# The RG-LRU's gate products as three products of split fp32r operands, in a streaming encoder trunk

**Profiler page.** The page is one execution under the profiler, slowest core; times in us unless marked ns, Lnnn a source line. Parts: engine busy times, 40 slices in busy tenths (PEclk is TensorE's granted clock), DMA queues, the critical chain, the costliest instruction groups (busy, mean ns, idle before and its releaser), DMA issues.

```text
span 1646.9 us, 27655 instructions
## 1 busy us (share of the span) xinstructions
PE 1583.6 (96%) x10590; PEld 1530.0 (93%) x10590; DVE 701.0 (43%) x1202; ACT 616.0 (37%) x1100; POOL 25.5 (2%) x31
## 2 busy tenths in 40 slices
PE   7999999989999999999999999998799999999996
PEld 6999999989999989998988999998699999999996
DVE  7444454442248773334544542341633333232334
ACT  6222322222237772234454542133551341431522
POOL 1000000000000000000000000000200000000001
PEclk9999999999999999999999999999799999999999
DMA  4645444412222322231431422432022222222221
GB/s 136 153 126 136 130 116 116 129 52 68 76 71 58 86 67 65 74 96 53 119 93 51 118 67 77 143 100 64 26 76 77 70 80 68 75 76 77 76 78 64
DMA packets 255669, 143.40 MB, mean 87 GB/s; under 512 B 7654, under 2 KB 252071, under 8 KB 255612
## 3 DMA queue, kind: packets, MB, share of 16 engines
q1 hardware_dynamic: 255620, 142.72, 30.7%
HBM read 129.86 MB, written 12.84 MB: 87 GB/s over the span
## 4 chain that ended last, share of the span: by engine, by line
PE 85%; DVE 7%; ACT 4%; issue 3%; DMA 1%; DVEq 0%; ACTq 0%; POOL 0%; SPq 0%
PE psum L540 72%; PE psum L674 2%; PE psum L638 2%; PE psum L806 1%; PE psum L643 1%; DVE arena L1404 1%; PE psum L669 1%; PE psum L849 1%; DVE arena L1644 1%; ACT arena L1171 1%; PE psum L654 1%; DVE arena L1792 1%; PE psum L606 1%; PE psum L617 1%; PE psum L844 1%
## 5 line engine op out<-in xcount | busy, mean ns | idle before, releaser
L540 PE MATMUL psum<-XH,w_hi 128*128 128x320 f32 x1936 | 610.8, 315 | 3.8 <-ACT arena L1161 1.8
L540 PE MATMUL psum<-XH,w_lo 128*128 128x320 f32 x1936 | 600.2, 310 | 0.0
L540 PE MATMUL psum<-XL,w_hi 128*128 128x320 f32 x1936 | 599.9, 310 | 0.0
L540 PEld LDWEIGHTS psum<-XH,w_hi 128*128 128x128 f32 x1936 | 365.5, 189 | 11.8 <-DVE w_lo L1386 5.3
L540 PEld LDWEIGHTS psum<-XL,w_hi 128*128 128x128 f32 x1936 | 365.5, 189 | 0.8
L540 PEld LDWEIGHTS psum<-XH,w_lo 128*128 128x128 f32 x1936 | 365.1, 189 | 0.0
L1386 DVE TENSOR_TENSOR w_lo<-w_raw,w_hi 128x1024 fp32r<-128x1024 f32 x185 | 226.3, 1223 | 299.1 <-ACT w_hi L1001 298.4
L540 PE MATMUL psum<-YH,w_hi 128*128 128x320 f32 x1024 | 318.2, 311 | 3.0 <-DVE YL L1777 2.0
L1001 ACT CAST w_hi<-w_raw 128x1024 fp32r<-128x1024 f32 x185 | 193.4, 1046 | 335.0 <-PE psum L540 305.7
L540 PE MATMUL psum<-YL,w_hi 128*128 128x320 f32 x1024 | 317.6, 310 | 0.0
L540 PE MATMUL psum<-YH,w_lo 128*128 128x320 f32 x1024 | 317.4, 310 | 0.0
(11 more groups left out here) (226 smaller groups left out, 1282.3 us busy)
## 6 DMA issues: line engine op xcount, KB each, us to landing
w_raw<-in_w_in_dram SPq DMA_DIRECT2D x88, 512.0 KB, 3.7
w_raw<-in_w_up_dram SPq DMA_DIRECT2D x32, 512.0 KB, 4.0
w_raw<-in_w_down_dram SPq DMA_DIRECT2D x32, 512.0 KB, 3.8
w_raw<-in_w_branch_dram SPq DMA_DIRECT2D x24, 512.0 KB, 3.9
arena<-in_cache_fox_k_dram SPq DMA_DIRECT2D x8, 1024.0 KB
arena<-in_cache_fox_v_dram SPq DMA_DIRECT2D x8, 1024.0 KB
out_dram<-arena SPq DMA_DIRECT2D x16, 256.0 KB, 2.5
arena<-in_state_gla_dram SPq DMA_DIRECT2D x4, 1024.0 KB, 5.4
```

Of the source, the lines that this page charges most:

```text
L540: mm = pe.matmul(Z[h][:, 0:HT], w[s][:, k, :], x[:, k, h * HT:(h + 1) * HT], start=(k == 0 and i == 0), stop=(k == KT - 1 and i == 2))
```

**Old kernel.**

| what | value |
|---|---|
| median of 3 runs | 1651.39 us |
| span of the profiled execution | 1646.9 us |
| busy: TensorE matmul / VectorE / ScalarE | 1583.6 (96%) / 701.0 (43%) / 616.0 (37%) us |
| chain that ended last | PE 85%, DVE 7%, ACT 4% |
| L1386, VectorE subtraction of 128x1024 (low part of weights) | 1223 ns each |
| L1824, VectorE subtraction of 128x320 (low part of an activation) | 492 ns each |
| L732, the gate products | 64 matmul records, from 482.5 to 602.7 us |
| granted TensorE clock, 482 to 601 us | 1.00 |

**Reference program.**

```python
xc, conv_new = causal_conv(lx, conv_buf, p['lru_conv_w'], p['lru_conv_b'])
...
xb = x.reshape(B, T, LRU_BLOCKS, LRU_BLOCK_DIM)          # x is xc
r = jax.nn.sigmoid(einsum('btni,nij->btnj', xb, w_a).reshape(B, T, W) + b_a)
i = jax.nn.sigmoid(einsum('btni,nij->btnj', xb, w_x).reshape(B, T, W) + b_x)
log_a = LRU_C * r * log_sigmoid(lam)
a = exp(log_a)
mult = sqrt(-expm1(2.0 * log_a))
u = mult * i * x
u = u.at[:, 0].add(a[:, 0] * h0)
h = scan over t of h = a * h + u                          # per channel
y_lru = gelu(lg) * h
```

**Patch.** The gate weights and the convolved input are split into a high and a low part, kept in new tiles (WGH, WGL, XGH, XGL). ScalarE makes the high parts behind the `hi` of the window's end, VectorE makes the low parts ahead of the recurrence's scan, and TensorE makes three products where it made one. The load of the next gate weights waits for the low parts, no longer for the products.

```diff
+        A_LG = -(-(A0 + 2 * P + 13 * T + XPW + 1 + D) // 8) * 8
+        XGH, XGL = (nc.alloc_sbuf_tensor_at(name, [P, T], F32R, ...) ...)
+        WGH, WGL = (nc.alloc_sbuf_tensor_at(name, [P, 2, P], F32R, ...) ...)
...
                 if not first:
-                    sp.wait_ge(g_mm, n.v)
+                    sp.wait_ge(xg_lo_done, n.v)
...
             def lru_gates(n):
-                pe.wait_ge(xc_ready, (n + 1).v)
-                pe.wait_ge(wg_in, (n * 32 + 32).v)
+                pe.wait_ge(xg_lo_done, (n + 1).v)
                 if n.terms or n.c > 0:
                     pe.wait_ge(r_act, n.v)
                 for i in range(2):
                     for h in range(2):
-                        mm = pe.matmul(bank[2 + 2 * i + h][:, 0:HT], WG[:, i, :], XC[:, h * HT:(h + 1) * HT],
-                                       start=True, stop=True)
+                        for j, (w, x) in enumerate(((WGH, XGH), (WGH, XGL), (WGL, XGH))):
+                            mm = pe.matmul(bank[2 + 2 * i + h][:, 0:HT], w[:, i, :], x[:, h * HT:(h + 1) * HT],
+                                           start=(j == 0), stop=(j == 2))
                 mm.then_inc(g_mm, 1)
...
                     act.activation(GQ[:, :], LG[:, :], ACT.Square, scale=GELU_B ** 0.5).then_inc(ge_sq, 1)
                     hi(b + 3, 1 - s)
+                    act.wait_ge(wg_in, (n * 32 + 32).v)
+                    act.copy(WGH[:, :, :], WG[:, :, :])
+                    act.wait_ge(xc_ready, (n + 1).v)
+                    act.copy(XGH[:, :], XC[:, :]).then_inc(xg_hi_done, 1)
                 if lag:
                     act.wait_ge(h_ready, n.v)
...
                     step(dve.scalar_tensor_tensor(out=UU[:, :], in0=UU[:, :], scalar=0.5, in1=MM[:, :], op0=ALU.mult, op1=ALU.mult))
-
+                if cur:
+                    dve.wait_ge(xg_hi_done, (n + 1).v)
+                    dve.tensor_tensor(WGL[:, :, :], WG[:, :, :], WGH[:, :, :].bitcast(F32), ALU.subtract)
+                    dve.tensor_tensor(XGL[:, :], XC[:, :], XGH[:, :].bitcast(F32), ALU.subtract).then_inc(xg_lo_done, 1)
+                if lag:
                     h0 = col[:, at(m), R_H0:R_H0 + NB].rearrange("p a b -> p (a b)").unsqueeze(2)
```

More of the change, by code:

```diff
@@ L187, in build @@
         arena = sb("arena", [P, ARENA])
+        arena_at = nc.sbuf_base - 4 * ARENA
         def carve(start, *shapes):
@@ L242, in build @@
             "wg_in xc_ready g_mm rx_act r_act a_act m_dve m_act h_ready yl_hi yl_done")
+        xg_hi_done, xg_lo_done = sems("xg_hi_done xg_lo_done")
         ge_sq, ge_dve, ge_act, ge_out, last_dve, last_pe, last_sb = sems(
@@ L277, in build @@
         XPS = XP[:, CONV_W - 1 + TP:XPW].rearrange("p (b t) -> p b t", b=NB)
+        A_LG = -(-(A0 + 2 * P + 13 * T + XPW + 1 + D) // 8) * 8
+        XGH, XGL = (nc.alloc_sbuf_tensor_at(name, [P, T], F32R, offset=arena_at + 4 * (A_LG + i * T))
+                    for i, name in enumerate(("xg_hi", "xg_lo")))
+        WGH, WGL = (nc.alloc_sbuf_tensor_at(name, [P, 2, P], F32R, offset=arena_at + 4 * (A_LG + 2 * T + i * 2 * P))
+                    for i, name in enumerate(("wg_hi", "wg_lo")))
+        assert A_LG + 2 * T + 4 * P <= ARENA
         (QG, KG, KTl, ZG, BC, E1, E2, E3, KEM, VT2, VN, QGB, S0, SA, OS, RG, GU, SG) = carve(
```

**Estimate beforehand.** The prediction took a ring through VectorE and ScalarE to bound each RG-LRU window; seven windows (8.8 us) plus perhaps 1 us at the first handover, less 0.4 us from the last gates, gave +9.4 us: 1660.8 us, range 1657.0 to 1666.0.

**Effect.** The edit cost 0.54% of the run time.

The changed kernel takes 1659.73 us (median of 5 runs, 1658.54 to 1659.93), the kernel before 1651.03 us beside it: slower by 8.7 us, ratio 1.0054 (95% interval 1.0042 to 1.0067).

What follows compares the result with a forecast made beforehand.

Steps and rivals of the forecast that it cites:

- closed ring of VectorE and ScalarE steps: RG-LRU window: convolution, UU, fix-up and scan, YH's cast, gates' tanh, exp, back to convolution; said to close the 17.26 us window.
- TensorE was not the limit: RG-LRU windows: 96 products, 13.9 us, and gates, about 2.2 us, fit in 17.26 us; shorter gates save slack only.
- The cost per window: VectorE between UU and the fix-up: two subtractions, 0.4 and 0.8 us, going on 1.25 us later; seven windows give 8.8 us.
- The first handover: Start of the stage: the high parts come behind a later `hi`, adding perhaps 1 us.
- The last gates: End of the stage: the last block's gates on TensorE give back 0.4 us.
- The gates' wait: TensorE's gates wait for the low parts, 2.1 us longer than before, absorbed by TensorE's slack and the longer window.
- The clock: TensorE: longer pauses might lower its granted clock, 1.00 before, for a larger loss; no size or separate chance given.
- The sum: Whole kernel: +9.4 us, nothing behind the stage returning it; chance of slower 0.92, the same 0.04, faster 0.04.

**Why the prediction was right.**

**The main cause.** The change lost 8.7 us because its two subtractions lie on VectorE between a recurrence's input (UU) and its scan, on a closed ring of VectorE and ScalarE steps that sets the length of each RG-LRU window (the work on one block of 128 channels). Scan to scan it went from 17.25 to 18.29 us. With the subtractions kept but plain fp32 gates that do not wait for them, it stayed at 18.29 us and the kernel stayed 7.4 us slower; with the subtractions left out but the casts and the twelve products kept, it was 17.25 us again and the kernel 2.3 us faster than before; with only the smaller subtraction left out it was 17.95 us.

**TensorE was not the limit, as foreseen.** The prediction read 96% busy as an average, added up 96 products and the gates to 16.1 us, and saw that a window lasts 17.26 us. (96 products at the 0.14 us that it names are 13.4 us, not 13.9; at the trace's mean spacing of 0.147 us they are 14.1, and the sum is 16.3, still under 17.26.) With three split products on operands that lay ready, the gates took 1.83 us instead of 2.17 and no window became shorter.

**The cost per window was sized a little high.** The prediction said 1.25 us: 0.1 of waiting for the high parts and two subtractions at 0.4 and 0.8 us, one after the other. It was 1.04 us. The high parts ended 0.09 us behind UU, within the pause that VectorE made behind UU anyway (0.16 us before, 0.12 after), so waiting for them added nothing; and on VectorE the first subtraction and the second, then the second and the next step, start 0.35 and 0.73 us apart although they last 0.42 and 0.82 us. Seven windows gave 7.3 us, not 8.8.

**The first handover**, ahead of the first scan, was put at 1 us because the high parts come later there. VectorE did wait for them there, 1.87 us. The first scan came 2.20 us later, relative to the stage's start, of which 1.04 is the ordinary window, so 1.16 us. This is a net figure: a wait of 1.24 us of ScalarE for weights, which the kernel before has there, is gone. With plain fp32 gates that wait for no low part the first scan came 0.77 us sooner.

**The last gates** were to give back 0.4 us. Nothing came back: the seventh scan and the last are 14.55 us apart before and 14.54 after, and from the last scan to VectorE's last step it is 3.98 and 3.99 us.

**The gates' wait** was put at 2.1 us more than before, to be absorbed. It was 2.0 us for four of the eight blocks and 1.06 us for the first two and the two that follow a fall of the clock. TensorE's slack did absorb it, except where the clock fell.

**The clock.** The prediction named it as a risk outside the sum. It came in part: behind two of the four waits of 2.0 us the granted clock fell to 0.50, the lower level of 1.2 GHz, for about 3 us, and products stood 0.27 us apart instead of 0.15. TensorE's next result reached ScalarE later, ScalarE made the high parts later, and VectorE waited 0.37 us for them; these two windows lasted 18.54 us, 0.49 us in all. With gates that wait for no low part the clock stayed at 1.00 in all six windows.

**The sum.** 6 windows at 1.04 us (6.25), 2.20 up to the first scan and 0.49 for the clock make 8.94 us, and the stage grew by 8.95. The prediction's 9.4 us were 8.8 + 1.0 - 0.4. The total was near partly by luck, as errors of both signs met: the window was too dear by 0.2 us each, the first handover too cheap by 0.16, the last gates were credited with a gain that did not come, and the clock's half microsecond was missing.

**A step behind the prediction that failed.** I held that TensorE's slack would also take gates that start later still. With the subtractions on GpSimd they started 3.0 us behind the high parts instead of 1.25 (537.53 to 538.78 in the changed kernel), ScalarE's tanh waited about 1.5 us for them in each window, the window grew to 20.3 us and the kernel took 1671.44 us.

**What to carry to other kernels.**

When several engines hand work round in a loop, measure the period of one instruction (here the scan) and follow which step releases the next, all the way round; a step inserted there costs its full spacing in every turn, whatever the busiest engine is, while a saving beside the ring is worth next to nothing (0.3 us per window of TensorE here). Before moving such a step to an idle engine, count the slack of the second way round that it opens, and what it does to the engine that it leaves: an overlapping GpSimd subtraction took back 0.32 of the 0.34 us saved. A wait that looks the same in one window may differ in the next: here the gates waited 2.0 us or 1.06, and the clock fell only behind two of the longer ones. To tell a step's cost from what it triggers, run the step without its use and the use without the step.

**What the runs showed of the hardware.**

GpSimd and VectorE slowed each other. A 128x640 subtraction on VectorE took 1.14 us instead of 0.82 where it began (536.74) before GpSimd's 128x256 one had ended (537.19); that one took 1.04 us, against 0.74 in the first window, where VectorE stood idle as it began. A copy of 8 columns on VectorE, 0.16 us otherwise, took 1.43 us in seven windows and ended (545.67) with GpSimd's 128x640 subtraction (545.64); the copy of one column just ahead of it took 0.14 us as ever. The Trainium skill, "SBUF — State Buffer", section "Who interferes with whom", says: "A DVE instruction with two SBUF inputs contends with a GpSimd instruction that reads SBUF". The two subtractions agree, with the numbers just given. Of VectorE's two-port modes, which a copy can enter, the same section of the Trainium skill says that whoever issues first has the shared ports for the whole instruction and the other is blocked. The copy of 8 columns fits that, as it ended with GpSimd's instruction; that it ran in such a mode no run shows.

On GpSimd the subtraction to fp32r took 0.80 us for 256 columns, against 0.42 us on VectorE. For 640 columns it took 2.11 us in the seven windows in which VectorE was at work beside it and 1.53 us in the first, where VectorE ran nothing, against 0.82 us on VectorE.

TensorE's granted clock fell to its lower level behind each of the eight waits of 2.3 to 2.8 us that the gates had with both subtractions on GpSimd (mean 0.91 in each stretch of 20 us), behind two of the four of 2.0 us in the changed kernel, behind two of the four of 1.97 us with the smaller subtraction on GpSimd, and behind none of six of 1.66 us with the smaller subtraction left out. With plain fp32 gates, five pauses of 1.57 us ahead of another block left it at 1.00 too. Why only two of four waits of 2.0 us isn't settled by these runs.
